# An expert's gate and up product by parts of the contraction, added and turned by a stacked identity

## The diff under test

All 8 parts of the contraction still go into four groups of 32 partitions, but each group now takes whole parts: k = 0 and 4 go to the first group, 1 and 5 to the second, and so on, with all 512 gate and up columns moving in one matmul. A group so holds a partial sum of everything. ScalarE copies gate and up (128x256 each) out of the bank. Four matmuls with these copies as the stationary and a 128x32 matrix `fold` (four 32x32 identities stacked) as the moving tile add the four groups and turn the result in one step. ScalarE takes the silu out of that bank, VectorE multiplies by the up part and so writes the stationary of the down product. VectorE's earlier product and its copy are gone.

```diff
@@ -599,13 +600,14 @@
         R = BUNCH * C
         assert R == P and EXPERTS % BUNCH == 0
         HG, YG = P // 2, D // 4
-        msg = [arena[:, i * HG:(i + 1) * HG] for i in range(2)]
-        mhid = [arena[:, 128 + i * HG:128 + (i + 1) * HG] for i in range(2)]
+        gu_sums = [arena[:, 0:FF], arena[:, 5888:5888 + FF]]
         mhT = [arena[:, 256 + i * 64:256 + i * 64 + KF * C] for i in range(2)]
         place = arena[:, 384:384 + R]
         val, gate2, gate_more, vrel, vover, gates = (arena[:, 512 + i * 2 * T:512 + (i + 1) * 2 * T] for i in range(6))
         gatecol = arena[:, 560:560 + BUNCHES + 1]
         placecol, gate_tmp, first_here = (arena[:, 578 + i:579 + i] for i in range(3))
+        fold = arena[:, 600:600 + C]
+        msg = both_silu[:, :]
         Y, Yhi, Ylo = arena[:, 640:640 + D], arenar[:, 1664:1664 + D], arenar[:, 2688:2688 + D]
         xeT = arena[:, 3712:3712 + KD * R].rearrange("p (k r) -> p k r", k=KD)
         G = arena[:, 4736:4736 + D]
...
@@ -1096,12 +1098,20 @@
                 act.wait_ge(s_ST, g + 1)
                 act.copy(S4[i], bank(b)).then_inc(s_S4, 1)
 
-            def silu(b, j):
+            def parts_out(b, j):
 
                 act.wait_ge(s_gu, b + 1)
                 if isinstance(b, int):
-                    wait(act, s_mhid, b - 1)
-                act.activation(msg[j % 2], bank(2 + j % 2)[:, 0:HG], ACT.Silu).then_inc(s_msl, 1)
+                    wait(act, s_mhT, b)
+                act.copy(gu_sums[0], bank(2 + j % 2)[:, 0:FF])
+                act.copy(gu_sums[1], bank(2 + j % 2)[:, FF:2 * FF]).then_inc(s_gus, 1)
+
+            def silu(b):
+
+                act.wait_ge(s_mhT, b + 1)
+                if isinstance(b, int):
+                    wait(act, s_mhTe, b)
+                act.activation(msg, bank(4)[:, 0:KF * C], ACT.Silu).then_inc(s_msl, 1)
 
             def y_out(b, j, rows):
 
...
@@ -1146,8 +1156,9 @@
                     act.wait_ge(s_cm, 8 * (BUNCHES - 1))
                     act.wait_ge(s_gc, BUNCHES)
                     act.activation(gated_places, S4[(BUNCHES - 1) % 3].bitcast(F32), ACT.Copy, scale=gatecol[:, BUNCHES - 1:BUNCHES]).then_inc(s_S4g, 1)
-                silu(b, b)
+                parts_out(b, b)
                 if b == EXPERTS - 1:
+                    silu(b)
                     y_of(b - 1)
                     continue
                 if g == 0:
...
@@ -1192,7 +1204,8 @@
                     placesT_out(i + BUNCHES, BUNCHES % 3, 5)
                     xT_out(i + BUNCHES, 0, 5)
                     xT_out(i + BUNCHES, 1, 5)
-                    silu(i + EXPERTS, 0)
+                    parts_out(i + EXPERTS, 0)
+                    silu(i + EXPERTS)
                     y_out(i + EXPERTS, 0, Yo)
                     y_high(i + BUNCHES, i + (EXPERTS + 1), Yo, Yohi, gatecol[0:C, BUNCHES:BUNCHES + 1])
             for t in range(T):
...
@@ -1764,30 +1777,33 @@
                 for k in range(KD):
                     if k % 4 == 0:
                         ready(k // 4)
-                    w = w13[:, :, k, :].rearrange("p g (h n q) -> p g h n q", h=2, q=KF)
-                    for i in range(4):
-                        last = pe.matmul(o[i * C:(i + 1) * C, 0:2 * HG], xeT[:, k, r * C:(r + 1) * C], w[:, :, i // 2, :, i % 2],
-                                         start=(k == 0), stop=(k == KD - 1), skip_group_check=True)
+                    rows = slice(k % 4 * C, (k % 4 + 1) * C)
+                    last = pe.matmul(o[rows, :].rearrange("p (g n) -> p g n", g=2), xeT[:, k, r * C:(r + 1) * C], w13[:, :, k, :],
+                                     start=(k < 4), stop=(k >= 4), skip_group_check=True)
                 last.then_inc(s_gu, 1)
 
             def expert_in(b):
 
                 pe.wait_ge(s_e13[b % E_SLOTS], 32 * (b // E_SLOTS + 1))
-                wait(pe, s_mhid, b - 1)
+                wait(pe, s_gus, b - 1)
                 gate_up(b, b % E_SLOTS, b % BUNCH, lambda i: pe.wait_ge(s_xT, 2 * (b // BUNCH) + i + 1))
 
-            def hidden(j):
-
-                for i in range(2):
-                    r = slice(i * HG, (i + 1) * HG)
-                    last = pe.matmul(bank(4)[r, 0:HG], mhid[j % 2], ident[:, r], start=True, stop=True, skip_group_check=True)
+            def turned_sums():
+
+                for g in range(2):
+                    for q in range(KF):
+                        at = (g * KF + q) * C
+                        last = pe.matmul(bank(4)[:, at:at + C], gu_sums[g].rearrange("p (n q) -> p n q", q=KF)[:, :, q], fold,
+                                         start=True, stop=True, skip_group_check=True)
                 last.then_inc(s_mhT, 1)
 
             def hidden_of(b):
 
-                pe.wait_ge(s_mhid, b + 1)
+                pe.wait_ge(s_gus, b + 1)
                 wait(pe, s_mhTe, b)
-                hidden(b)
+                if b == 0:
+                    pe.wait_ge(s_sel, 2)
+                turned_sums()
 
             def down(j, slot):
 
...
@@ -2483,6 +2499,8 @@
             me.link(dve.tensor_tensor(first_choices(gate2), by_choice(gates[:, 0:T]), by_choice(x1), ALU.mult))
             dve.tensor_tensor(first_choices(gate_more), by_choice(gates[:, 0:T]), first_choices(gate2), ALU.subtract).then_inc(s_gates, 1)
 
+            dve.tensor_reduce(fold, ident[:, :].rearrange("p (g n) -> p n g", g=4), AX, ALU.add).then_inc(s_sel, 1)
+
             def extra_blocks(b):
 
                 if b == 1:
...
@@ -2492,13 +2510,6 @@
                     me.link(dve.tensor_reduce(ovf[0:1, 0:SPILL], ovm[0:1, :, :], AX, ALU.add))
                     dve.tensor_scalar(ovf_i[0:1, 0:SPILL], ovf[0:1, 0:SPILL], EXPERTS - 1.0, None, ALU.min).then_inc(s_tabs, 1)
 
-            def hid(b, j):
-
-                dve.wait_ge(s_msl, b + 1)
-                if isinstance(b, int):
-                    wait(dve, s_mhT, b - 1)
-                dve.tensor_tensor(mhid[j % 2], msg[j % 2], bank(2 + j % 2)[:, HG:2 * HG], ALU.mult).then_inc(s_mhid, 1)
-
             def y_out(b, j, rows):
 
                 dve.wait_ge(s_my, b + 1)
...
@@ -2514,10 +2525,10 @@
 
             def hT_out(b, j):
 
-                dve.wait_ge(s_mhT, b + 1)
+                dve.wait_ge(s_msl, b + 1)
                 if isinstance(b, int):
                     wait(dve, s_my, b - 1)
-                dve.tensor_copy(mhT[j % 2], bank(4)[:, 0:KF * C]).then_inc(s_mhTe, 1)
+                dve.tensor_tensor(mhT[j % 2], msg, bank(4)[:, KF * C:2 * KF * C], ALU.mult).then_inc(s_mhTe, 1)
 
             def y_low(g, src, hi, dst, gate):
 
...
@@ -2547,7 +2558,6 @@
                 g, r = divmod(b, BUNCH)
                 if b == EXPERTS - 2:
                     n_over = dve.value_load(ovf_i[0:1, SPILL:SPILL + 1], min_val=0, max_val=SPILL)
-                hid(b, b)
                 if b == EXPERTS - 1:
                     hT_out(b, b)
                     y_of(b - 1)
```

More of the change, by code:

```diff
@@ L124, in program @@
         both_eps = sb("both_eps", 4)
+        both_silu = sb("silu", 64)
         FX = 2560
@@ L334, in program @@
         s_msl = sem("moe_silu")
-        s_mhid = sem("moe_hidden")
-        s_mhT = sem("moe_hiddenT")
+        s_gus = sem("moe_gate_up_parts_out")
+        s_mhT = sem("moe_gate_up_turned")
         s_mhTe = sem("moe_hiddenT_out")
@@ L667, in program @@
         xw = rpart(2 * T)
-        obe, ovf, ovc = arena[:, 5760:5760 + EXPERTS], arena[:, 5824:5824 + SPILL + 1], arena[:, 5860:5860 + SPILL]
+        obe, ovf, ovc = arena[:, 5760:5760 + EXPERTS], arena[:, 5824:5824 + SPILL + 1], arena[:, 5856:5856 + SPILL]
         assert arena_at[0] <= 3712
@@ L1940, in _ @@
                     gate_up(0, 0, 0, lambda k: None)
-                    pe.wait_ge(s_mhid, i + (EXPERTS + 1))
+                    pe.wait_ge(s_gus, i + (EXPERTS + 1))
                     pe.wait_ge(s_mhTe, i + EXPERTS)
-                    hidden(0)
+                    turned_sums()
                     pe.wait_ge(s_mhTe, i + (EXPERTS + 1))
@@ L2600, in _ @@
                     dve.tensor_scalar(vrel, vrel, -float(C), None, ALU.add)
-                    hid(i + EXPERTS, 0)
                     hT_out(i + EXPERTS, 0)
```

## What the kernel has to compute

```python
def expert_block(args):            # for each block of tokens xb of expert e
    xb, e = args
    hid = jax.nn.silu(xb @ w1[e]) * (xb @ w3[e])   # w1, w3: 1024 x 256
    return hid @ w2[e]                             # w2: 256 x 1024
```

## Baseline

| what | before |
|---|---|
| times of three runs | 1445.76, 1450.27, 1452.58 us (median 1450.27) |
| span of the profiled execution | 1449.5 us |
| PE busy | 1386.8 us (96%), 11116 matmuls |
| DVE, ACT busy | 526.3 us (36%), 522.3 us (36%) |
| HBM read | 289.27 MB, 201 GB/s over the span |
| DMA in slices 28 to 39 of 40 (36.2 us each) | 410 to 420 GB/s, busy share 9 tenths |

### Its profile

How to read it: one execution, slowest core, us unless ns; L and a number is a source line. 1 busy time by engine, 2 the same in 40 slices (tenths; PEclk the granted TensorE clock), 3 DMA queues, 4 the chain that set the end, 5 groups by cost and what they waited for, 6 DMA issues and landing times. The chain is left out here.

```text
span 1449.5 us, 26659 instructions
## 1 busy us (share of the span) xinstructions
PE 1386.8 (96%) x11116; PEld 1038.9 (72%) x11116; DVE 526.3 (36%) x1256; ACT 522.3 (36%) x1096; POOL 474.6 (33%) x457
## 2 busy tenths in 40 slices
PE   6999999999999999999989999999999999889986
PEld 5788886668788888888868786866666665555553
DVE  3102107752221200221244604264554554454435
ACT  4325438863422322322345533342223222222222
POOL 5334545553544444444355854410000000000000
PEclk9999999999999999999999999999999999999999
DMA  5133215304133124231232311669999999999994
GB/s 188 59 118 116 96 59 173 112 16 160 58 117 105 41 94 153 73 116 61 89 116 73 106 69 59 241 253 382 410 419 419 419 419 420 419 420 420 420 420 183
DMA packets 89561, 293.22 MB, mean 202 GB/s; under 512 B 9308, under 2 KB 38144, under 8 KB 64864
## 3 DMA queue, kind: packets, MB, share of 16 engines
q1 hardware_dynamic: 89040, 290.35, 51.9%
q0 software_dynamic: 288, 1.05, 0.2%
q10 hardware_dynamic: 112, 0.09, 0.0%
HBM read 289.27 MB, written 2.13 MB: 201 GB/s over the span
## 5 line engine op out<-in xcount | busy, mean ns | idle before, releaser
L496 POOL TENSOR_TENSOR wring_halves<-wring,wring_halves 128x512 fp32r<-128x512 f32 x274 | 356.6, 1306 | 379.9 <-ACT wring_halves L491 378.2
L491 ACT CAST wring_halves<-wring 128x512 fp32r<-128x512 f32 x274 | 168.3, 621 | 433.2 <-PE ps L1223 412.2
L1221 PE MATMUL ps<-wring_halves,big_halves 128*128 128x512 f32 x612 | 241.6, 395 | 3.7 <-POOL wring_halves L496 2.6
L1221 PE MATMUL ps<-hT_halves,wring_halves 128*128 128x512 f32 x480 | 187.4, 390 | 2.4 <-DVE big_halves L1981 2.4
L1222 PE MATMUL ps<-big_halves,wring_halves 128*128 128x512 f32 x480 | 186.8, 389 | 0.0
L1223 PE MATMUL ps<-hT_halves,wring_halves 128*128 128x512 f32 x480 | 186.7, 389 | 0.0
L2668 POOL TENSOR_TENSOR rstd<-rstd,half 128x1 f32<-128x1 f32 (+1 forms) x21 | 13.6, 647 | 507.7 <-DVE rstd L2621 478.5
L1222 PE MATMUL ps<-wring_halves,hT_halves 128*128 128x512 f32 x436 | 170.7, 391 | 0.0
L1223 PE MATMUL ps<-wring_halves,hT_halves 128*128 128x512 f32 x436 | 170.6, 391 | 0.0
L1221 PEld LDWEIGHTS ps<-wring_halves,big_halves 128*128 128x128 f32 x612 | 115.4, 189 | 31.9 <-POOL wring_halves L496 5.7
L1742 PE MATMUL ps<-xn,fixed 128*128 128x512 f32 x256 | 119.2, 608 | 1.1 <-DVE fixed L2416 1.1
(11 more groups left out here) (348 smaller groups left out, 1986.3 us busy)
## 6 DMA issues: line engine op xcount, KB each, us to landing
big<-in_moe_w_dram SPq DMA_DIRECT2D x90, 1024.0 KB, 24.7
wring<-in_moe_w_dram SPq DMA_DIRECT2D x70, 1024.0 KB, 25.2
wring<-in_ffn_w_in_dram SPq DMA_DIRECT2D x22, 1024.0 KB, 7.3
hT<-in_moe_w_dram SPq DMA_DIRECT2D x20, 1024.0 KB, 24.3
wring<-in_fox_w_in_dram SPq DMA_DIRECT2D x7, 2048.0 KB, 8.7
wring<-in_gla_w_in_dram SPq DMA_DIRECT2D x6, 2048.0 KB, 7.9
mkv<-in_moe_w_dram SPq DMA_DIRECT2D x12, 1024.0 KB, 26.1
wring<-in_ffn_w_out_dram SPq DMA_DIRECT2D x4, 2048.0 KB, 7.8
```

Source lines behind the costliest of these rows:

```text
L491: act.copy(hi, src).then_inc(s_hi, 1)
L496: pool.tensor_tensor(lo, src, hi, ALU.subtract).then_inc(s_lo, 1)
L1221: pe.matmul(out, lhs[1], rhs[0], start=start, stop=False)
```

## A guess before measuring

At 7.35 us an expert TensorE no longer catches up with transfers at 7.5 us; the last expert starts at 1434 against 1424.97, tail unchanged, so 9 us more: 1458 us, range 1448 to 1468.

## Measured

New time over old: 1.007, so slower.

The changed kernel takes 1460.65 us (median of 4 runs, 1457.50 to 1464.33) against 1449.62 us before in the same comparison: a ratio of 1.007, 95% interval 1.0046 to 1.0094, so 11 us slower. The forecast was 1458. The profiled executions lie only 6.3 us apart (1449.5 and 1455.8), because the changed one reached the experts 4.0 us sooner: its first gate and up product starts at 974.11 us, before at 978.15. That part of the kernel is the same in both, and over the seven profiled executions shown here it starts between 974 and 980 us, so the 4 us are spread and no gain of the change.

A forecast was written before the change was run, and what follows sets the result against it.

The forecast's parts named there:

- The stage has two limits close together: Experts' stage: transfers need 7.5 us an expert, TensorE 6.7 us; TensorE starts behind, catches up at about expert 34, then waits.
- The price on TensorE: TensorE, each expert: the four float32 matmuls of the new turn make it about 0.68 us dearer, near 7.35 instead of 6.67.
- The wider gate and up product: TensorE, each expert: 16 records of 512 columns instead of 64 of 128 take 1.85 to 1.95 us, against 1.96.
- The last 29 experts at 7.35 us, less 7 us for the lighter last bunch: End of experts' stage: from expert 34 at 1228, this puts the start of expert 63 at 1434, against 1424.97.
- The tail unchanged: Behind the last expert's start: gains a turn and copies, loses the wait for the last weights; taken as unchanged.
- ScalarE's copies and the order of the loop: Experts' stage: ScalarE gains some 0.8 us of copies but has slack; 2 us or more lie between turn and down product.
- The way to the other side: Experts' stage: at most 0.45 us more an expert, TensorE still catches up, time stays 1449 us; within half a per cent 0.41.

## Review

### Why the prediction was right in its mechanism, and where its sizes were off

The main cause of the 11 us: adding and turning the four partial sums takes TensorE four float32 matmuls with full 128x128 stationaries an expert, 0.95 to 1.06 us where the old turn took 0.27, while the wider product gives back only 0.10 us. TensorE so needs 7.34 us an expert instead of 6.72. The weights arrive every 7.45 to 7.5 us (products that wait for them start 7.45 us apart, and 3.146 MB at 420 GB/s are 7.49), and TensorE starts the stage behind them, by about 34 x (7.45 - 6.72) = 25 us (an estimate from where it caught up). At 6.72 it caught up at about expert 34 and the transfers set the end; at 7.34 it gains only 0.1 us an expert, never catches up and sets the end itself. With the turn cut to one matmul and all else of the change kept, the kernel took 1448.3 us. With nothing but three idle matmuls of that kind an expert added to the kernel before, it took 1465.7 us.

Step by step:

- **The stage has two limits close together, and before the change the transfers set the end.** Right. With half of w2 not transferred the old kernel fell from 1450.8 to 1422.1 us, and the changed kernel, at 1461.2 us, gained nothing by the same cut. With full transfers the rate of 419 to 421 GB/s did not change with the kernel. The Trainium skill, "DMA: Bandwidth & Descriptors", section "Where 436 GB/s comes from", puts the ceiling of the 16 SBUF ports at 435 GB/s; the trace's 420 is 97% of that, so by that ceiling the rate had little left to give. The section also has the HBM side bind such transfers at about 358 GB/s; the rate measured here lies above that, and the measurement decides.
- **The price on TensorE, forecast as 0.68 us an expert.** Nearly right. The paces give 7.34 - 6.72 = 0.62 us, and the pair with half of w2 not transferred gives 39 us over 63 experts, 0.62 us as well. It was forecast as 7.35 against 6.67: the new pace was right, the old one 0.05 us too low. The sizing by the nearest row, eight records with a full stationary and 3 moving columns (0.98 us), was good: the turn came to 0.95 to 1.06. The Trainium skill, "TensorE: Matmul & The Clock Gate", section "LDWEIGHTS (loading the stationary operand)", says that a load costs by its columns, whatever its rows, P/1.2 ns for P columns. By that, an estimate from the page, eight loads of 128 columns are 853 ns and the old turn's four of 64 columns 213 ns. The trace agrees in kind and is higher: 0.95 to 1.06 us and 0.27 us.
- **The wider gate and up product gains 0.01 to 0.11 us.** Right: 1.85 to 1.86 us for 1.96. Both forms move 1024 columns through each of the four groups of partitions (eight times 128, twice 512), and 16 records instead of 64 saved only 0.10 us.
- **The last 29 experts at 7.35 us, less 7 us for the lighter last bunch.** The 7 us were mis-sized, and this is the step that missed most. The 29 experts took 209.8 us where the forecast had 206: at the measured pace they would be 213.0, so the lighter bunch gave back 3.2 us and not 7 (2.4 in the old kernel with half of w2 not transferred). The 34 experts ahead of them lost 21.7 us where 34 x 0.68 = 23.1 was forecast, which goes the other way. So the distance from the first to the last expert grew by 11.2 us (446.82 to 458.05), where 9 were forecast. The first product of the kernel before, whose expert 34 and last expert follow at 1204.75 and 1424.97:

```profile
978.15 2.07 PE L1769 MATMUL ps<-big,arena 128*32 128x128 f32 x64 [0.32 <-ACT arena L1092]
```

The first product, expert 34 and the last expert of the changed kernel:

```profile
974.11 1.92 PE L1781 MATMUL ps<-big,arena 128*32 128x512 f32 x16 [0.32 <-ACT arena L1094]
...
1222.37 1.92 PE L1781 MATMUL ps<-big,arena 128*32 128x512 f32 x16
...
1432.16 1.92 PE L1781 MATMUL ps<-wring,arena 128*32 128x512 f32 x16
```

- **The tail unchanged.** Nearly right as a sum, 24.5 us from the last product's start to the end before (1424.97 to 1449.5) and 23.6 after (1432.16 to 1455.8), but by parts that cancel, and that was luck. The chain of the last expert is longer, with a wait of 0.77 us for ScalarE's copies: where neither kernel waits for weights (half of w2 not transferred), it takes 6.5 us from the last product to the twelve closing matmuls in the old kernel and 8.2 in the changed one. With full transfers it is 7.2 and 7.6, as the old kernel's very last down product starts only at 1429.93, and the changed kernel's last two run as one block of 32 records. And the twelve closing matmuls took 7.34 us before, at a granted clock of 0.61, and 5.93 us at 1.00 after. Timeline, before and then changed:

```profile
1432.18 7.34 PE L1961 MATMUL ps<-arena,fixed 128*128 128x512 f32 x12 [1.18 <-DVE arena L2506]
...
1439.79 5.93 PE L1977 MATMUL ps<-arena,fixed 128*128 128x512 f32 x12 [1.94 <-DVE arena L2517]
```

Stretches of 4 us within these, before and then changed (the last figures are clock, DMA share and GB/s):

```profile
1433.00:1437.00 4.00, 4.00 (x7) 1.36 (x6) 1.58 (x3) 0.72 (x1) 0.00 (x0) 0.61 0.00 0
...
1440.00:1444.00 4.00, 3.98 (x9) 1.32 (x9) 2.31 (x5) 1.15 (x2) 0.00 (x1) 1.00 0.02 4
```

- **ScalarE's copies and the order of the loop cost nothing in the stage.** Right: from 1000 to 1430 us the changed kernel's matmuls wait for other engines 0.8 us in all (for VectorE's one-hot rows), none of the product or the turn for ScalarE; and all copies were there when only the turn was cut to one matmul (1448.3 us).
- **The way to the other side: up to 0.45 us more an expert, TensorE still catches up and the time stays.** The price was 0.62 us, so it did not come. With one idle matmul added to the kernel before, 0.27 us an expert, it took 1452.2 us against 1450.4, so 1.8 us of the 17 show. An estimate of the threshold: with half of w2 not transferred the old kernel's products span 419.19 us, with full transfers 446.82, so TensorE had 27.6 us to spare, 0.44 us an expert. Of the changed kernel's 39 us that leaves the 11 measured. Nothing between 0.27 and 0.62 us was tried.

### What to carry to other kernels

Where a stream of weights and an engine run at nearly one pace, time added to the engine is free until it can no longer make good the lag it starts with, and then each addition counts for every item: look at where the engine catches up, not only at which of the two is slower per item. Taking all the transfers' excess away in both kernels (half of w2 here) shows an engine's full price, 39 us, where the full kernels show only 11. Fewer and wider matmuls save little when the columns through each group stay the same; count the weight loads that a rearrangement brings, since eight records with a full 128-column float32 stationary took 0.98 us for 3 moving columns and 0.95 to 1.06 for 32, where four records with 64 columns in the stationary took 0.27: the time went with the stationary and hardly with the moving columns.

### What was not expected of the hardware

Within the experts' stage, from 1000 us on, TensorE's granted clock fell only in the kernels that wait for weights. In the kernel before, a product that had waited 3.04 us for its weights took 3.57 us instead of 2.03, and the granted clock was 0.57 from 1395 to 1399 us. With one idle matmul an expert added, the last product but one did the same: 3.53 us after a wait of 2.02. There about 1.5 us of that run's 1.8 could be this, though it was not isolated; in the kernel before a shorter gap soon after (7.00 us between two products instead of 7.45) made up for it. Kernel before:

```profile
1395.17 3.57 PE L1769 MATMUL ps<-hT,arena 128*32 128x128 f32 x64 [3.04 <-DMA hT<-in_moe_w_dram]
```

With one idle matmul an expert:

```profile
1400.00:1420.00 20.00, 16.30 (x246) 12.03 (x242) 9.10 (x19) 4.35 (x10) 0.00 (x0) 0.96 1.01 418
```

The same split shows in the twelve closing matmuls behind the experts. In the three kernels that had waited for weights (before, one idle matmul, one turn instead of four) they took 7.34 to 7.56 us at a granted clock of 0.57 to 0.61; in the four where TensorE set the pace (the changed kernel, three idle matmuls, and both with half of w2) 5.93 to 5.94 us at 1.00. In the changed kernel the clock was 1.00 in every stretch from 1050 to 1420 us. So the kernels that had waited for weights also had some 1.4 us of slower matmuls behind the stage, which their waits do not show. This is one execution of each kernel.
